# Reordering the output projection, the cross-attention query and the memory projections of a hybrid layer

**Trace summary.** How to read it: one execution, slowest core, us unless ns; L and a number is a source line. 1 busy time by engine, 2 the same in 40 slices (tenths; PEclk the granted TensorE clock), 3 DMA queues, 4 the chain that set the end, 5 groups by cost and what they waited for, 6 DMA issues and landing times.

```text
span 1073.5 us, 23430 instructions; the slowest of 8 cores (1064.2 to 1073.5 us)
## 1 busy us (share of the span) xinstructions
PE 927.1 (86%) x10592; PEld 516.0 (48%) x10592; DVE 356.9 (33%) x734; ACT 214.7 (20%) x484; POOL 45.9 (4%) x104
## 2 busy tenths in 40 slices
PE   8999999999999999999999999798666666666664
PEld 7765566667777767676764543432111111111111
DVE  4777355656565655646444001110000000000001
ACT  5511122333334242414222000100000000000000
POOL 8510000000000000000000000000000000000000
PEclk9999999999999999999999999899999999999998
DMA  7769931111111111112199958999999999999994
GB/s 224 241 214 309 338 124 38 45 43 42 52 42 42 52 42 42 51 43 90 33 304 342 329 190 272 343 344 329 338 346 340 335 342 344 332 346 340 335 343 156
DMA packets 43747, 226.90 MB, mean 211 GB/s; under 512 B 5136, under 2 KB 6160, under 8 KB 20352
## 3 DMA queue, kind: packets, MB, share of 16 engines
q1 hardware_dynamic: 42368, 219.70, 61.6%
q0 software_dynamic: 1136, 5.68, 1.7%
q10 hardware_dynamic: 144, 0.03, 0.0%
HBM read 224.87 MB, written 0.52 MB: 210 GB/s over the span
## 4 chain that ended last, share of the span: by engine, by line
PE 60%; DMA 31%; DVE 3%; POOL 2%; issue 1%; ACT 1%; DVEq 1%; SPq 0%; POOLq 0%; ACTq 0%
DMA ring_b<-in_w_stream 12%; PE ps L1220 11%; DMA ring_a<-in_w_stream 10%; PE ps L1226 9%; DMA ring_c<-in_w_stream 9%; PE ps L1222 7%; PE ps L1221 7%; PE ps L1597 5%; PE ps L1585 4%; PE ps L1460 2%; PE ps L1452 2%; PE ps L1731 2%; PE ps L1288 1%; PE ps L1279 1%; PE ps L1270 1%
## 5 line engine op out<-in xcount | busy, mean ns | idle before, releaser
L1220 PE MATMUL ps<-act_hi,w_hi 128*128 128x512 f32 x336 | 156.8, 467 | 2.5 <-DVE w_lo L804 2.5
L1221 PE MATMUL ps<-act_lo,w_hi 128*128 128x512 f32 x336 | 133.1, 396 | 0.0
L1222 PE MATMUL ps<-act_hi,w_lo 128*128 128x512 f32 x336 | 133.0, 396 | 0.0
L1206 DVE TENSOR_TENSOR relu_ff<-relu_ff 128x512 f32<-128x512 f32 x8 | 5.5, 692 | 312.7 <-ACT relu_ff L790 312.7
L804 DVE TENSOR_TENSOR w_lo<-w_raw,w_hi 128x512 fp32r<-128x512 f32 (+1 forms) x104 | 72.0, 695 | 79.2 <-ACT w_hi L585 79.0
L1220 PEld LDWEIGHTS ps<-act_hi,w_hi 128*128 128x128 f32 x336 | 63.1, 188 | 31.8 <-issue 12.2
L585 ACT ACTIVATE w_hi<-w_raw 128x512 fp32r<-128x512 f32 (+1 forms) x104 | 63.2, 609 | 74.3 <-PE ps L1222 65.6
L1585 PE MATMUL ps<-ring_b,ff_turned 128*64 128x512 f32 x208 | 50.3, 604 | 28.8 <-DMA ring_b<-in_w_stream 28.1
L1222 PEld LDWEIGHTS ps<-act_hi,w_lo 128*128 128x128 f32 x336 | 63.6, 189 | 14.9
L1731 PE MATMUL ps<-ring_b,h_turned 128*64 128x512 f32 x216 | 51.1, 601 | 22.7 <-DMA ring_b<-in_w_stream 22.7
L585 ACT ACTIVATE ff_turned<-ps 128x512 f32<-128x512 f32 x8 | 4.8, 597 | 318.6 <-PE ps L1230 318.6
(11 more groups left out here) (335 smaller groups left out, 1269.5 us busy)
## 6 DMA issues: line engine op xcount, KB each, us to landing
ring_b<-in_w_stream SPq DMA_DIRECT2D x69, 1024.0 KB, 33.3
ring_c<-in_w_stream SPq DMA_DIRECT2D x61, 1024.0 KB, 32.8
ring_a<-in_w_stream SPq DMA_DIRECT2D x50, 1024.0 KB, 19.6
w_raw<-in_w_split SPq DMA_DIRECT2D x96, 256.0 KB, 2.8
x_t<-in_x_turned SPq DMA_DIRECT2D x8, 512.0 KB, 6.8
ring_a<-in_mem_turned POOLq DMA_DIRECT2D x1, 2048.0 KB, 7.9
w_raw<-in_w_lora SPq DMA_DIRECT2D x8, 128.0 KB, 6.0
ring_a<-in_a_bias POOLq DMA_DIRECT2D x1, 1024.0 KB, 6.3
```

What stands on the lines that cost most here:

```text
L1220: mm(dst, a_hi, b_hi, start=start, stop=False)
L1221: mm(dst, a_hi, b_lo, start=False, stop=False)
L1222: return mm(dst, a_lo, b_hi, start=False, stop=stop)
```

**Old kernel.**

| what | value |
|---|---|
| time before, two runs | 1074.66 and 1106.7 us (median 1090.68) |
| profiled execution: its own time, its span | 1075.25 us, 1073.5 us |
| spans of the eight cores | 1064.2 to 1073.5 us |
| TensorE busy | 927.1 us (86%) |
| VectorE busy / ScalarE busy | 356.9 us (33%) / 214.7 us (20%) |
| read from HBM | 224.87 MB |
| stream units of 1024 KB | 50 in ring_a, 69 in ring_b, 61 in ring_c |

**Reference program.**

```python
h = h + jnp.concatenate([y_a, y_b, y_c], axis=-1) @ w_out[l]      # attention, RWKV-7, sliding GQA

xn = rms_norm(h, norm_x[l])
mn = rms_norm(mem, norm_mem[l])
q = (xn @ x_wq[l]).reshape(b, s, X_HEADS, X_HEAD_DIM)
k = (mn @ x_wk[l]).reshape(b, m, X_HEADS, X_HEAD_DIM)
v = (mn @ x_wv[l]).reshape(b, m, X_HEADS, X_HEAD_DIM)
logits = jnp.einsum('bshd,bmhd->bhsm', q, k).astype(jnp.float32) * (X_HEAD_DIM ** -0.5)
p = jax.nn.softmax(logits, axis=-1).astype(v.dtype)
o = jnp.einsum('bhsm,bmhd->bshd', p, v).reshape(b, s, X_WIDTH)
h = h + o @ x_wo[l]

xn = rms_norm(h, norm_mlp[l])
h = h + jnp.square(jax.nn.relu(xn @ mlp_w1[l])) @ mlp_w2[l]
```

**Patch.** W_out's remaining 12 units now follow the first memory-key unit, the attention rows last among them. Memory-key units 2 and 3 come behind W_out, around the turning of h and its norm sum; the four query units follow, then the fourth key unit and the four value units, each put between two steps of the norm and the cross attention. The stream is laid out in the same new order. The group norm's square root is taken ahead of the attention's exponentials, with two more table loads on ScalarE, and VectorE scales the RWKV output before it divides the attention's rows. The copies of keys and values out of the accumulators move behind the query's. The number of matmuls, units and bytes is the same.

```diff
--- before.py
+++ after.py
@@ -59,13 +59,14 @@
...
 OWN_FIRST, OWN_UNITS = 12, 20
-WO_ORDER = list(range(12, 16)) + list(range(0, 12))
+WO_ORDER = list(range(12, 16)) + list(range(4, 12)) + list(range(0, 4))
 K_WO = OWN_UNITS
-K_MEMK = K_WO + 4
-K_MEMV = K_MEMK + 4
-K_WOA = K_MEMV + 4
-K_XQ = K_WOA + 12
-K_XO = K_XQ + 4
+K_WOB = K_WO + 5
+K_WO_END = K_WOB + 12
+K_XQ = K_WO_END + 2
+K_MEMK = (K_WO + 4, K_WO_END, K_WO_END + 1, K_XQ + 4)
+K_MEMV = K_XQ + 5
+K_XO = K_MEMV + 4
 K_MLP = K_XO + 4
...
@@ -743,19 +744,16 @@
...
             nc.scalar.activation(own_sq, y_all[:, :, :].rearrange("p a b -> p (a b)"), ACT.Square).then_inc(s["ysq_ready"], 1)
-            for t in range(A_TILES):
-                attention_exp(t)
             load_tables(ACT.Sqrt)
...
             nc.scalar.activation(own_sq, bank(BANK_VAR), ACT.Sqrt, bias=gn_eps[:, 0:1]).then_inc(s["var_sqrt"], 1)
+            load_tables(ACT.Exp)
+            for t in range(A_TILES):
+                attention_exp(t)
             for t in range(A_TILES):
...
             copy(yT[:, 0:4, :].rearrange("p a b -> p (a b)"), ps[:, BANK_AOUT, 0:A_TILES * L]).then_inc(s["o_ev"], 1)
-            for b in range(MEM_BLOCKS):
-                act.wait_ge(s["xkT_mm"], b + 1)
-                copy(xkT[:, :, b * P:(b + 1) * P],
-                     bank(BANKS_MEMK[b]).rearrange("p (h m) -> p h m", h=X_HEADS)).then_inc(s["xkT_ev"], 1)
 
...
@@ -766,10 +764,15 @@
...
 
+            load_tables(ACT.Sqrt)
             norm_stats(0)
...
             copy(xqT.rearrange("p j t -> p (j t)"), ps[:, 7, 0:2 * P]).then_inc(s["xqT_ev"], 1)
+            for b in range(MEM_BLOCKS):
+                act.wait_ge(s["xkT_mm"], b + 1)
+                copy(xkT[:, :, b * P:(b + 1) * P],
+                     bank(BANKS_MEMK[b]).rearrange("p (h m) -> p h m", h=X_HEADS)).then_inc(s["xkT_ev"], 1)
             act.wait_ge(s["xs_neg"], 1)
...
@@ -1136,27 +1139,28 @@
...
 
-            for t in range(A_TILES):
+            for t in range(2):
                 attention_max(t)
-            for t in range(A_TILES):
-                attention_divide(t)
             dve.wait_ge(s["var_sqrt"], 1)
             V.reciprocal(own_sq, own_sq)
+            for t in range(2, A_TILES):
+                attention_max(t)
             dve.drain()
...
             V.tensor_tensor(yT[:, 4:12, :], y_all[:, :, :], v_own[:, :, :], ALU.add).then_inc(s["y_done"], 1)
-
-            dve.wait_ge(s["norm_ready"], 2)
-            for dst, banks, k, done in ((xk_tok, BANKS_MEMK, K_MEMK + 4, "xk_ev"), (xv, BANKS_MEMV, K_MEMV + 4, "xv_ev")):
-                dve.wait_ge(s["unit_used"], k)
+            for t in range(A_TILES):
+                attention_divide(t)
+
+            def memory_out(dst, banks, used, done):
+                dve.wait_ge(s["unit_used"], used)
                 for b in range(MEM_BLOCKS):
...
             def add_to_h(k):
-                dve.wait_ge(s["unit_used"], (K_XQ, K_MLP, K_ALL)[k])
+                dve.wait_ge(s["unit_used"], (K_WO_END, K_MLP, K_ALL)[k])
                 if k == 0:
...
@@ -1165,7 +1169,7 @@
...
                 dve.wait_ge(s["norm_mm"], k + 3)
-                V.tensor_reduce(rms_h[:, 0:1], ps[:, 5 if k < 2 else 0, 0:2], axis=AXIS_X, op=ALU.add)
+                V.tensor_reduce(rms_h[:, 0:1], ps[:, 5 if k == 1 else 0, 0:2], axis=AXIS_X, op=ALU.add)
                 dve.drain()
...
@@ -1184,9 +1188,11 @@
...
             inverse_norm(0)
-            dve.wait_ge(s["unit_used"], K_XO)
+            dve.wait_ge(s["unit_used"], K_XQ + 4)
             dve.wait_ge(s["norm_ready"], 3)
             V.tensor_scalar(xq_s, ps[:, 6, 0:N_MEM], rms_h[:, 2:3], X_SCALE, ALU.mult, ALU.mult).then_inc(s["xq_ev"], 1)
+            dve.wait_ge(s["norm_ready"], 2)
+            memory_out(xk_tok, BANKS_MEMK, K_MEMV, "xk_ev")
             dve.wait_ge(s["xs_mm"], 1)
...
@@ -1196,6 +1202,7 @@
...
                 V.tensor_scalar(x_p[:, j, :], x_p[:, j, :], x_c[:, j, 3:4], None, ALU.mult).then_inc(s["xp_ready"], 1)
+            memory_out(xv, BANKS_MEMV, K_XO, "xv_ev")
             add_to_h(1)
...
@@ -1586,10 +1593,10 @@
...
             def mixed_out(i):
-                to_h(K_WO + i if i < 4 else K_WOA + i - 4, yT[:, WO_ORDER[i], :], i == 0, i == KT - 1, BANKS_WO)
+                to_h(K_WO + i if i < 4 else K_WOB + i - 4, yT[:, WO_ORDER[i], :], i == 0, i == KT - 1, BANKS_WO)
 
             def mem_unit(k, j, banks):
-                w = raw(k + j)
+                w = raw(k)
                 pe.wait_ge(s["mem_gained"], KT)
...
@@ -1630,40 +1637,6 @@
...
 
-            for t in range(2):
-                attention_scores(t)
-            pe.wait_ge(s["u_ev"], NC * PAIRS)
-            pe.wait_ge(s["in_evac"], 2 * PAIRS + 2)
-            mixed_out(0)
-            for t in range(2, 4):
-                attention_scores(t)
-            mixed_out(1)
-            pe.wait_ge(s["ysq_ready"], 1)
-            mm(bank(BANK_VAR), mean2[:, :], own_sq, start=True, stop=True).then_inc(s["fin_mm"], 1)
-            mixed_out(2)
-            mixed_out(3)
-            pe.wait_ge(s["in_evac"], 2 * PAIRS + 4)
-            mem_unit(K_MEMK, 0, BANKS_MEMK)
-            for t in range(2):
-                attention_turn(t)
-            mem_unit(K_MEMK, 1, BANKS_MEMK)
-            for t in range(2, 4):
-                attention_turn(t)
-            mem_unit(K_MEMK, 2, BANKS_MEMK)
-            attention_out()
-            mem_unit(K_MEMK, 3, BANKS_MEMK)
-            pe.wait_ge(s["pT_ev"], 1 + A_TILES)
-            mem_unit(K_MEMV, 0, BANKS_MEMV)
-            for b in range(MEM_BLOCKS):
-                turn_keys(b)
-            for j in range(1, 4):
-                mem_unit(K_MEMV, j, BANKS_MEMV)
-            pe.wait_ge(s["o_ev"], 2)
-            pe.wait_ge(s["y_done"], 1)
-            for i in range(4, KT):
-                mixed_out(i)
-            pe.wait_ge(s["xkT_ev"], 2)
-
             def norm_stat(k, b):
...
@@ -1675,13 +1648,7 @@
...
 
-            turn_h(0, (3, 7))
-            pe.wait_ge(s["xv_ev"], 2)
-            norm_stat(0, 5)
-
-
-            pe.wait_ge(s["hT_ev"], 2)
-            for j in range(4):
+            def cross_query(j):
                 w = raw(K_XQ + j)
...
@@ -1689,23 +1656,63 @@
...
                 last.then_inc(s["unit_used"], 1)
+
+            for t in range(2):
+                attention_scores(t)
+            pe.wait_ge(s["ysq_ready"], 1)
+            mm(bank(BANK_VAR), mean2[:, :], own_sq, start=True, stop=True).then_inc(s["fin_mm"], 1)
+            pe.wait_ge(s["u_ev"], NC * PAIRS)
+            pe.wait_ge(s["in_evac"], 2 * PAIRS + 2)
+            mixed_out(0)
+            for t in range(2, 4):
+                attention_scores(t)
+            for i in range(1, 4):
+                mixed_out(i)
+            pe.wait_ge(s["in_evac"], 2 * PAIRS + 4)
+            mem_unit(K_MEMK[0], 0, BANKS_MEMK)
+            pe.wait_ge(s["y_done"], 1)
+            for t in range(4):
+                attention_turn(t)
+                mixed_out(4 + t)
+            for i in range(8, 12):
+                mixed_out(i)
+            attention_out()
+            pe.wait_ge(s["o_ev"], 2)
+            for i in range(12, KT):
+                mixed_out(i)
+            mem_unit(K_MEMK[1], 1, BANKS_MEMK)
+            turn_h(0, (3, 7))
+            norm_stat(0, 0)
+            mem_unit(K_MEMK[2], 2, BANKS_MEMK)
+            pe.wait_ge(s["hT_ev"], 2)
+            for j in range(4):
+                cross_query(j)
+            mem_unit(K_MEMK[3], 3, BANKS_MEMK)
             pe.wait_ge(s["xq_ev"], 1)
...
             last.then_inc(s["xqT_mm"], 1)
+            pe.wait_ge(s["pT_ev"], 1 + A_TILES)
+            mem_unit(K_MEMV, 0, BANKS_MEMV)
+            for b in range(MEM_BLOCKS):
+                turn_keys(b)
+            mem_unit(K_MEMV + 1, 1, BANKS_MEMV)
             pe.wait_ge(s["xqT_ev"], 1)
+            pe.wait_ge(s["xkT_ev"], 2)
             for j in range(2):
...
             last.then_inc(s["xs_mm"], 1)
-            pe.wait_ge(s["xv_ev"], 2)
+            mem_unit(K_MEMV + 2, 2, BANKS_MEMV)
             for j in range(2):
...
             last.then_inc(s["xpT_mm"], 1)
+            mem_unit(K_MEMV + 3, 3, BANKS_MEMV)
             pe.wait_ge(s["xpT_ev"], 1)
+            pe.wait_ge(s["xv_ev"], 2)
             for h in range(X_HEADS):
...
@@ -1790,8 +1797,9 @@
...
     wo_tiles = rows(np.concatenate([wo[0:1536], wo[1536 + q_cols]]), 1)[WO_ORDER]
-    stream = [small, receptance, queries, wo_tiles[0:4], rows(arr(x_wk)[0], 4), rows(arr(x_wv)[0], 4), wo_tiles[4:],
-              rows(arr(x_wq)[0], 4), rows(arr(x_wo)[0], 1)]
+    mem_k = rows(arr(x_wk)[0], 4)
+    stream = [small, receptance, queries, wo_tiles[0:4], mem_k[0:1], wo_tiles[4:], mem_k[1:3], rows(arr(x_wq)[0], 4),
+              mem_k[3:4], rows(arr(x_wv)[0], 4), rows(arr(x_wo)[0], 1)]
     w1, w2 = arr(mlp_w1)[0], arr(mlp_w2)[0]
...
         f = slice(c * CHUNK_W, (c + 1) * CHUNK_W)
```

**Predicted.** The prediction took the stream of weights to bound the kernel from the last chain on: 15.3 us of stop less 3 us of losses gave 12 us gained from 1074.7 us, so 1063 us, range 1057 to 1075 us.

**Effect.** Run time went down by 1.4%.

The kernel after takes 1062.11 us (median of 11 runs, 1057.74 to 1112.34); the kernel before took 1077.59 us beside it (median of 10, 1074.66 to 1123.56). In some executions of any kernel two or more cores run at a lower granted clock and take longer, and the ratios leave out the executions most slowed by this. The ratio is 0.9861, 95% interval 0.9841 to 0.9882. Of 1076.3 us, the median of before on that count, it takes 15.0 us.

The account below looks back on a forecast made before the run.

Parts of the forecast that it names:

- The stop: Weight stream between 620 and 650 us, kernel before: shares 0.61, 0.30 and 0.56, so 3.9 + 7.0 + 4.4 = 15.3 us lost.
- The bound of 15.3 us: Whole kernel: no more than 15.3 us (1.4%) to be had from the change; over 2% faster given a chance of 0.03.
- Some 3 us: Taken off the gain: 2 to 4 us lost near 680 us, perhaps another microsecond at first use of the attention's slot.
- Catching up: Near 680 us, at the last value unit: seven units at 7.0 us per slot let the stream lose 2 to 4 us.
- the filled waits: Memory units partly fill TensorE's waits between dependent steps: 1.5 us idle in 660 to 670, 3.6 us in 680 to 690.
- The ways to lose: Late group norm result or last value units: ring full near 680 us, say 20 us, about 1080 us; over 2% slower 0.04.

**Why the prediction was right, and which term was mis-sized.**

**What bounds the kernel.** The prediction said that from the last chain on the stream of weights sets the end, not TensorE. So it is. With half of the memory units' matmuls left out of the kernel before, which is 28 us less for TensorE, it took 0.987 of its time (some 14 us less), and the same cut in the kernel after left it at 0.988 of the kernel before, no better than without the cut. In both kernels the DMA moves 339 to 341 GB/s from 800 to 1000 us at a share of 0.99 to 1.00, while TensorE works 63 of 100 us. The Trainium skill, page "HBM Reference", section "Specifications (TRN2)", gives about 358 GB/s as the share of one core when both of a pair stream; this case's 340 GB/s with eight cores streaming is 5% below it.

**The main cause.** The kernel before had eight memory units in a row, each 7.0 us on TensorE, while the DMA fills a slot in 3.1 us. The ring took up the difference until 610 to 625 us, depending on the core; then the DMA stopped between units until about 650 us, for 15.1 to 19.1 us in all. (Only 17 of its 19 slots could help: two hold the memory tokens until the last value unit is done. In the kernel after that is not until 684 us, and no stop shows from it.) The stop came back in full at the end, since the MLP behind it is bound by the same stream: over the eight cores the mean stop fell by 16.4 us and the mean span by 16.5 us. The change breaks the row: one key unit, then twelve W_out units of 1.85 us, then the others spread between query units and dependent steps. The stop is then 0.0 to 1.1 us on every core, and the kernel 15.0 us faster (ratio 0.9861, 0.9841 to 0.9882). The kernel before with the memory units' matmuls halved shows it from the other side: old order, units of 3.5 us, stops of 0.0 to 0.7 us, the same gain (0.987).

**The bound of 15.3 us.** The prediction said that no more than the stop is to be had, and put the stop at 15.3 us from the slowest core alone. The first part held, and for the metric the number did too, at 15.0 us. As a bound for the kernel it was too low: the stops of the other cores were up to 19.1 us, 16.9 us in the mean, and the mean span fell by 16.5 us. The slowest core is not the one with the longest stop. Core 0 of the kernel before lost 19.1 us and yet had a span of 1064.2 us, as it began its stream at 533 us instead of 537 and needed some 9 us less than core 5 apart from start and stop; why it needed less stays open.

**The term that was mis-sized.** Some 3 us were taken off: 2 to 4 us for the stream catching up with TensorE at the last value unit near 680 us, one for the slot that the attention holds. In the kernel after the slowest core shows a share of 0.96 in 670 to 680 us and 1.00 in 680 to 690, hence 0.4 us, no core lost more than 0.4 us there, and nothing was lost at the attention's slot (SyncE waited 13.9 us for it at 617 us, yet the DMA share stayed at 1.00, as it still had issued units to load). So the forecast of 1063 us and a gain of 12 us stood against 1062.11 us and 15.0 us. That the time came out within 1 us is luck in part: the sum started from 1074.7 us, where the kernel before had a median of 1076.3 us in the measurement beside the change. Catching up was foreseen at the right place, since cores 1 and 2 have their lowest share, 0.84 and 0.86, at 680 to 682 us; the last value unit is finished at 684.4 us on core 0. But a loss of 2 to 4 us in some 140 us of stream is finer than a count of units by hand can be.

**The waits between dependent steps.** The prediction gave the filled waits no price of their own, and that was right as long as the ring is well filled. With the old order and halved memory units the waits were all there, TensorE at 5.25 of 10 us busy and a granted clock of 0.69, and the full gain was had. In the kernel before the steps from the last query unit to the first output unit take 15 us, from 676.7 to 691.8 us, in which no unit is finished, at a DMA share of 0.98 to 1.00: sixteen short units just ahead had freed their slots. What the prediction didn't say is that the same stretch costs time where long units stand ahead of it. With W_out first and the other seven memory units in one block ahead of these steps the kernel took 0.9918 of before, and its stream stopped for 4.8 to 7.6 us, most of it from 690 to 700 us, at the end of 15.6 us in which TensorE finished no unit. Memory units between those steps free a slot every 7 to 8 us there. That is what the spreading is for. The idle time of TensorE matters only as a part of such a stretch, and how large a part was not measured.

**The ways to lose.** The prediction's strongest way to a slower kernel was a stop of some 20 us near 680 us. It didn't come, as the group norm's result was there in time: on the slowest core no idle time stands before the first W_out unit behind the key unit, at 598.9 us. With the new order on VectorE and ScalarE alone, in the kernel before, the stop stayed at 14.9 to 16.6 us. The ratio was 0.9938 (0.988 to 0.9996), but over the cores with a mean granted clock of 0.975 or more the mean span was 1073.6 us against 1073.3 us of the kernel before beside it, so this part gains nothing by itself.

**How much of the change was needed.** With only the four value units moved and the key units still ahead of W_out, the stops were 0.0 to 2.1 us and the ratio 0.9862 (0.9747 to 0.9976), beside 0.9887 (0.9801 to 0.9973) of the whole change on the same chip; the mean spans of the cores with a mean clock of 0.975 or more were 1058.9 and 1059.3 us. Four units of 7.0 us in a row fit the ring, eight do not; that W_out comes first is not what counts. How many between four and eight the ring takes was not tried.

**What to carry to other kernels.**

When a stage bound by DMA follows one bound by compute over a shared ring, look for the stretches where the DMA share falls below 1 and price a reordering by them: here the stop came back at the end in full, and nothing else did. Read them on all cores, as here they differed by 4 us from core to core. Count, for each stretch of the order of use, how long the consumer takes per slot against the time to fill one; a row of long units, or of steps that free no slot, may last only as long as the slots loaded ahead do, and mixing long units with short ones cost nothing here. An engine's busy time, its waits and its clock are no measure of the gain: here 28 us less work on an engine that was 100% busy gave some 14 us, those of the stop, in one order and nothing in the other.

**What the runs showed of the hardware beyond that.**

A wait of the issuing engine is not a stop of the DMA. In the kernel after SyncE waited 13.9 us for the attention's slot, while the share of the DMA engines was 0.98 to 1.02 in the stretches of 10 us from 590 to 630 us, since units of 1024 KB lay in its queue with 22 to 31 us (median, by part of the ring) from issue to landing. The Trainium skill, page "DMA: Bandwidth & Descriptors", section "Anatomy of one DMA — SWDGE (gpsimd) path", says that "any semaphore wait happens on the issuing sequencer before dispatch"; the trace agrees: the wait shows at SyncE, and the DMA goes on with what was issued.

A lower granted clock of TensorE showed no cost where the stream sets the pace: in the kernel before with the memory units' matmuls halved, core 1 ran at 0.81 from 680 to 820 us with a DMA share of 0.98 to 1.02 and a span of 1060.3 us; core 5 of the same execution, at 1.00, began its stream at the same time, 540 us, and had 1058.9 us. Ahead of the last chain it did cost: cores 6 and 7 of the same execution, at a mean clock of 0.96 (core 6 at 0.84 from 100 to 300 us, core 5 at 0.98 to 1.00), began their stream at 551 and 556 us instead of 535 to 541 us and ended at 1070.5 and 1076.5 us.
